# Bias rows from 128-row products, stick-breaking scores in row halves, latent scores in three passes, and a merged transfer at the opening of a decoder layer

### What is the reference?

```python
h = rms_norm(x, g_mix)                       # x 512 x 1024, float32
c_q, c_kv, k_r, sb_q, sb_k, sb_v, gate_a, gate_b = split(h @ w_in)
q  = rms_norm(c_q, g_q_lat) @ w_uq           # 8 heads, 64 + 32 rotary
kv = rms_norm(c_kv, g_kv_lat) @ w_ukv        # latent rank 128
o_a = softmax_attention(q, kv, rope(k_r))    # causal
z = einsum('qhd,khd->hqk', sb_q, sb_k) / 8   # 8 heads of 64
o_b = stick_breaking(z) @ sb_v
merged = sigmoid(gate_a + b_gate[0]) * (o_a @ w_a) + sigmoid(gate_b + b_gate[1]) * (o_b @ w_b)
x = x + merged @ w_o
x = x + cross_attention(rms_norm(x, g_x), rms_norm(mem, g_mem)) @ w_xo
x = x + (silu(hf @ w_gate) * (hf @ w_up)) @ w_down     # hf = rms_norm(x, g_ffn)
return rms_norm(x, g_final)
```

### What does the change do?

The bias comes as 8 rows of 256 on 8 partitions of a tile that is otherwise zero, is split into a rounded part and a rest, and is multiplied by 128-row selectors (`side_rows`) made from the identity: 8 products of 128 x 128 by 256 columns, with two products of ones behind them. The stick-breaking scores, 16 products against block-diagonal queries, become 32 products of 64 rows by 64 columns, alternating the two row halves of the array and two banks. The latent scores use split numbers in three passes in place of one float32 product. The x and weight transfers of the third and fourth k tile become one each. The program has the same number of weight units in the same slots.

```diff
-X_CHUNKS = ((0, 1), (1, 2), (2, 3), (3, 4), (4, 6), (6, 8))
+X_CHUNKS = ((0, 1), (1, 2), (2, 4), (4, 6), (6, 8))
-V_PIECES = (((0, 1), (1, 2), (2, 3), (3, 4)), ((0, 2), (2, 4)))
+V_PIECES = (((0, 1), (1, 2), (2, 4)), ((0, 2), (2, 4)))
...
-                    sp_q.wait_ge(z_mm, NT)
+                    sp_q.wait_ge(z_mm, NT + 2)
...
-            pe.wait_ge(warm_ok, 1)
+            pe.wait_ge(fill_ok, 1)
             ones_products(WARM)
-            pe.wait_ge(bias_in, 16)
+            pe.wait_ge(bias_parts_ok, 2)
             for g in range(2):
-                for side in range(2):
-                    last = pe.matmul(ps[5 + g][side * OWN:(side + 1) * OWN, :], ones[0:1, 0:OWN], b_gate[:, 2 * g + side, :], start=True, stop=True)
+                for part in range(2):
+                    r = 2 * (2 * g + part)
+                    for n, row in enumerate((b_hi, b_lo)):
+                        last = pe.matmul(ps[5 + g][:, part * 256:(part + 1) * 256], side_rows[:, r:r + 2, :], row[:, :],
+                                         start=n == 0, stop=n == 1)
                 last.then_inc(bias_mm, 1)
+            ones_products(2)
...
-            pe.wait_ge(q_abs_ok, 1)
+            pe.wait_ge(q_lo_ok, 1)
...
-            pe.wait_ge(cn_t_ok, 1)
+            pe.wait_ge(cn_lo_ok, 1)
...
-                pe.matmul(ps[i][:, :], q_abs[:, tok(i)], cn_t[:, :], start=True, stop=False)
+                three(ps[i][:, :], q_hi[:, tok(i)], q_lo[:, tok(i)], cn_hi[:, :], cn_lo[:, :], True, False)
...
-            for t in (3, 2, 1, 0):
+            def score(t, i, side):
+
+                r = slice(side * OWN, (side + 1) * OWN)
+                return pe.matmul(ps[t][:, (2 * i + side) * OWN:(2 * i + side + 1) * OWN], sbk[r, i, tok(t)], sbq_diag[r, i, r],
+                                 start=side == t % 2 and i == 0, stop=True, skip_group_check=True)
+            for t in (3, 1):
                 for i in range(PAIRS):
-                    last = pe.matmul(ps[t][:, tok(i)], sbk[:, i, tok(t)], sbq_diag[:, i, :], start=i == 0, stop=True, skip_group_check=True)
+                    score(t, i, 1)
+                    last = score(t - 1, i, 0)
                 last.then_inc(z_mm, 1)
+            for n, t in enumerate((3, 1)):
+                pe.wait_ge(z_mm, n + 1)
+                for i in range(PAIRS):
+                    here, below = score(t, i, 0), score(t - 1, i, 1)
+                here.then_inc(z_mm, 1)
+                below.then_inc(z_mm, 1)
...
             act.dma_start(par[:, :], small).then_inc(small_in, 16)
-            act.dma_start(b_gate[:, :, :], bias).then_inc(bias_in, 16)
+            act.wait_ge(fill_ok, 2)
+            act.dma_start(b_gate[0:8, :], bias).then_inc(bias_in, 16)
...
             act.wait_ge(small_in, 16)
+            act.wait_ge(bias_in, 16)
+            act.activation(b_hi[:, :], b_gate[:, :], ACT.Copy).then_inc(bias_ok, 1)
             for k in range(KD):
...
-            dve.memset(ones[:, :], 1.0).then_inc(warm_ok, 1)
+            dve.memset(ones[:, :], 1.0).then_inc(fill_ok, 1)
+            dve.memset(b_gate[:, :], 0.0).then_inc(fill_ok, 1)
+            dve.wait_ge(pool_const, 1)
+            dve.tensor_copy(side_rows[:, :, :], ident[:, 0:8].unsqueeze(2).to_broadcast([P, 8, OWN])).then_inc(bias_parts_ok, 1)
+            dve.wait_ge(bias_ok, 1)
+            dve.tensor_tensor(b_lo[:, :], b_gate[:, :], fl(b_hi[:, :]), ALU.subtract).then_inc(bias_parts_ok, 1)
             dve.wait_ge(small_in, 16)
...
-                dve.wait_ge(z_mm, n + 1)
+                dve.wait_ge(z_mm, n + 3)
```

More of the change, by code:

```diff
@@ L148, in build @@
         spare_rows = [slot_m, slot_m + 2 * KB] + [at[0] + 2 * KB * n for n in range(4)]
-        b_gate = sb_at("b_gate", [1, 4, S], F32, at[0])
+        side_rows = sb_at("side_rows", [P, 8, OWN], F32R, at[0])
+        b_gate, b_hi, b_lo = (sb_at(n, [P, 256], dt, at[0] + 2 * KB + KB * i)
+                              for i, (n, dt) in enumerate((("b_gate", F32), ("b_hi", F32R), ("b_lo", F32R))))
         act_row.append(sb("act_row1", [P, S]))
@@ L161, in build @@
         c_raw = sb("c_raw", [P, NT, KVR + ROPE])
-        kr_tmp, kr_one, kr = sb("kr_tmp", [P, NT, ROPE]), sb("kr_one", [P, NT, ROPE]), sb("kr", [P, NT, PAIRS, ROPE])
-        cn_t, kr_t, q_abs = (sb(n, [P, S]) for n in ("cn_t", "kr_t", "q_abs"))
+        kr_tmp, kr_one = sb("kr_tmp", [P, NT, ROPE]), sb("kr_one", [P, NT, ROPE])
+        cn_lo = sb_at("cn_lo", [P, S], F32R, at[0])
+        kr = sb("kr", [P, NT, PAIRS, ROPE])
+        cn_hi, kr_t, q_hi = sb("cn_hi", [P, S], F32R), sb("kr_t", [P, S]), sb("q_hi", [P, S], F32R)
         q_rope = sb("q_rope", [P, 2, OWN])
+        q_lo = sb_at("q_lo", [P, S], F32R, at[0])
         q_diag = sb("q_diag", [P, PAIRS, P])
@@ L218, in build @@
         va_in = [[sem(f"va_in{s}{p}") for p in range(len(V_PIECES[s]) - 1)] for s in range(2)]
-        warm_ok, last_in = sem("warm_ok"), sem("last_in")
+        fill_ok, last_in = sem("fill_ok"), sem("last_in")
         small_in, xo_in, ukv_in, mem_in, y_out = map(sem, ("small_in", "xo_in", "ukv_in", "mem_in", "y_out"))
@@ L230, in build @@
             sem, ("qn_row_ok", "rope_row_ok", "nope_mm", "rope_mm", "q_diag_ok", "q_rope_ok"))
-        kt_mm, cn_t_ok, kr_t_ok, sbk_mm, sbk_ok, q_abs_mm, q_abs_ok = map(
-            sem, ("kt_mm", "cn_t_ok", "kr_t_ok", "sbk_mm", "sbk_ok", "q_abs_mm", "q_abs_ok"))
+        kt_mm, cn_hi_ok, cn_lo_ok, kr_t_ok, sbk_mm, sbk_ok, q_abs_mm, q_hi_ok, q_lo_ok = map(
+            sem, ("kt_mm", "cn_hi_ok", "cn_lo_ok", "kr_t_ok", "sbk_mm", "sbk_ok", "q_abs_mm", "q_hi_ok", "q_lo_ok"))
         sbq_row_ok, sbq_mm, sbq_ok = map(sem, ("sbq_row_ok", "sbq_mm", "sbq_ok"))
@@ L237, in build @@
         bias_in, bias_mm, bias_ok, g_ok, g_exp_ok = map(sem, ("bias_in", "bias_mm", "bias_ok", "g_ok", "g_exp_ok"))
+        bias_parts_ok = sem("bias_parts_ok")
         z_mm, z_ok, l_ok, sp_ok, sums_ok, w_mm, a_ok, pvb_mm, ob_ok = map(
@@ L337, in va_piece @@
                                stream[OFFS[s] + P * k0 * VC:OFFS[s] + P * k1 * VC].rearrange("(p c) -> p c", p=P)).then_inc(done, 16)
-            for k in range(4):
-                x_chunk(k)
-                va_piece(0, k)
+            for n in range(3):
+                x_chunk(n)
+                va_piece(0, n)
             for n in range(2):
-                x_chunk(4 + n)
+                x_chunk(3 + n)
                 va_piece(1, n)
@@ L838, in _ @@
             act.wait_ge(kt_mm, 1)
-            act.activation(cn_t[:, :], ps[0][:, :], ACT.Copy, scale=par[:, R_KV:R_KV + 1]).then_inc(cn_t_ok, 1)
+            act.activation(cn_hi[:, :], ps[0][:, :], ACT.Copy, scale=par[:, R_KV:R_KV + 1]).then_inc(cn_hi_ok, 1)
             split_hi(5, 0)
@@ L846, in _ @@
             act.wait_ge(q_abs_mm, 1)
-            act.activation(q_abs[:, :], ps[5][:, :], ACT.Copy).then_inc(q_abs_ok, 1)
+            act.activation(q_hi[:, :], ps[5][:, :], ACT.Copy).then_inc(q_hi_ok, 1)
             act.wait_ge(sbk_mm, 2)
@@ L1056, in gate_row @@
                 dve.wait_ge(unit_done, U_G[g] + 4)
-                dve.wait_ge(bias_ok, g + 1)
+                dve.wait_ge(bias_ok, g + 2)
                 dve.scalar_tensor_tensor(out=sig[:, g, :], in0=ps[4 + g][:, :], scalar=rs_own[:, :], in1=sig[:, g, :],
@@ L1105, in _ @@
             dve.tensor_copy(kr_t[:, :], ps[1][:, :]).then_inc(kr_t_ok, 1)
+            dve.wait_ge(cn_hi_ok, 1)
+            dve.scalar_tensor_tensor(out=cn_lo[:, :], in0=ps[0][:, :], scalar=par[:, R_KV:R_KV + 1], in1=fl(cn_hi[:, :]),
+                                     op0=ALU.mult, op1=ALU.subtract).then_inc(cn_lo_ok, 1)
             split_lo(5, 0)
@@ L1112, in _ @@
             diagonal(sbq_diag, 7, sbq_ok)
+            dve.wait_ge(q_hi_ok, 1)
+            dve.tensor_tensor(q_lo[:, :], ps[5][:, :], fl(q_hi[:, :]), ALU.subtract).then_inc(q_lo_ok, 1)
             def sigmoid(g):
@@ L1328 @@
     gains = [_np.asarray(g).reshape(-1, P).T for g in (g_mix, g_x, g_mem, g_ffn, g_final, g_q_lat)]
-    bias = _np.ascontiguousarray(_np.asarray(b_gate).reshape(2, 4, 2, P).transpose(0, 2, 1, 3)).reshape(1, 4, S)
+    bias = _np.ascontiguousarray(_np.asarray(b_gate).reshape(2, 4, 2, P).transpose(0, 2, 1, 3).reshape(2, 2, 2, 256).transpose(0, 2, 1, 3)).reshape(8, 256)
     spread = _np.broadcast_to
```

### What did one profiled run look like?

How to read it: one execution, slowest core, us unless ns; L and a number is a source line. 1 busy time by engine, 2 the same in 40 slices (tenths; PEclk the granted TensorE clock), 3 DMA queues, 4 the chain that set the end, 5 groups by cost and what they waited for, 6 DMA issues and landing times.

```text
span 233.1 us, 3550 instructions; the slowest of 8 cores (229.5 to 233.1 us)
## 1 busy us (share of the span) xinstructions
PE 223.9 (96%) x1456; PEld 149.8 (64%) x1456; DVE 111.5 (48%) x183; ACT 81.1 (35%) x156; POOL 18.9 (8%) x37
## 2 busy tenths in 40 slices
PE   8999999999999999999999999999999999999682
PEld 7599978997438833879857966784333333565361
DVE  3598682840653594667899133431341344250001
ACT  4697381803501370557964142131121101110001
POOL 4000006993000000000000000000000000000000
PEclk9999999999999999999999999999999999999999
DMA  6999999999999959999999999999999999999961
GB/s 147 295 312 334 343 340 326 305 288 329 333 295 329 356 159 347 319 295 336 344 347 337 343 340 340 350 342 353 340 346 340 311 309 344 332 343 332 357 245 46
DMA packets 12114, 73.02 MB, mean 313 GB/s; under 512 B 1473, under 2 KB 2241, under 8 KB 4161
## 3 DMA queue, kind: packets, MB, share of 16 engines
q1 hardware_dynamic: 11952, 72.75, 94.0%
q10 hardware_dynamic: 146, 0.05, 0.1%
HBM read 72.54 MB, written 0.26 MB: 312 GB/s over the span
## 4 chain that ended last, share of the span: by engine, by line
PE 90%; DMA 6%; DVE 1%; ACT 1%; issue 0%; DVEq 0%; ACTq 0%
PE ps L389 26%; PE ps L362 11%; PE ps L363 11%; PE ps L364 11%; PE ps L400 6%; DMA w_raw<-stream 6%; PE ps L727 4%; PE ps L372 2%; PE ps L431 2%; PE ps L453 2%; PE ps L575 2%; PE ps L460 2%; PE ps L595 2%; PE ps L589 1%; PE ps L635 1%; PE ps L693 1%
## 5 line engine op out<-in xcount | busy, mean ns | idle before, releaser
L389 PE MATMUL ps<-w_raw,h_f 128*64 128x512 f32 (+1 forms) x192 | 39.7, 561 | 0.0
L389 PEld LDWEIGHTS ps<-w_raw,h_f 128*64 128x64 f32 x192 | 13.0, 137 | 21.3 <-issue 19.7
L1005 DVE TENSOR_TENSOR w_lo<-w_raw,w_hi 128x336 fp32r<-128x336 f32 (+3 forms) x19 | 21.2, 1125 | 10.0 <-ACT w_hi L781 9.8
L727 PE MATMUL ps<-w_raw,f_t 128*64 128x256 f32 x176 | 20.5, 382 | 3.4 <-DMA w_raw<-stream 3.4
L362 PE MATMUL ps<-w_hi,h_hi 128*128 128x336 f32 x64 | 21.4, 334 | 0.0
L363 PE MATMUL ps<-w_lo,h_hi 128*128 128x336 f32 x64 | 21.1, 330 | 0.0
L364 PE MATMUL ps<-w_hi,h_lo 128*128 128x336 f32 x64 | 21.1, 329 | 0.0
L727 PEld LDWEIGHTS ps<-w_raw,f_t 128*64 128x64 f32 x176 | 13.0, 137 | 10.0 <-issue 5.3
L781 ACT ACTIVATE w_hi<-w_raw 128x336 fp32r<-128x336 f32 (+3 forms) x19 | 18.2, 973 | 1.4 <-DMA w_raw<-stream 1.2
L1257 DVE TENSOR_SCALAR f_s<-f_e 128x256 f32<-128x256 f32 (+1 forms) x6 | 1.7, 283 | 27.7 <-ACT f_e L949 27.7
L389 PE MATMUL ps<-w_raw,h_own 128*64 128x512 f32 x64 | 14.2, 595 | 0.0
(11 more groups left out here) (250 smaller groups left out, 394.0 us busy)
## 6 DMA issues: line engine op xcount, KB each, us to landing
w_raw<-stream SPq DMA_DIRECT2D x61, 1024.0 KB, 12.4
w_raw<-stream SPq DMA_DIRECT2D x2, 672.0 KB, 12.8
x_t<-x SPq DMA_DIRECT2D x4, 256.0 KB, 5.6
x_t<-x SPq DMA_DIRECT2D x2, 512.0 KB, 8.9
mem_t<-mem SPq DMA_DIRECT2D x1, 1024.0 KB, 16.0
w_raw<-stream SPq DMA_DIRECT2D x2, 512.0 KB, 12.5
w_raw<-stream SPq DMA_DIRECT2D x1, 768.0 KB, 7.2
w_raw<-stream SPq DMA_DIRECT2D x4, 168.0 KB, 5.9
```

Source lines behind the costliest of these rows:

```text
L389: last = pe.matmul(ps[bank][i * OWN:(i + 1) * OWN, 0:n], acts[:, k_first + kk, :], w[:, c:c + n], start=start and kk == 0, stop=stop and k ...
L727: return pe.matmul(ps[5 + part][side * OWN:(side + 1) * OWN, 0:256], f_t[:, first + kk, :], w_raw[SLOT[u]][:, c:c + 256], start=False, sto ...
L1005: dve.tensor_tensor(w_lo[SLOT[u]][:, part], w_raw[SLOT[u]][:, part], fl(w_hi[HI_SLOT[s]][:, part]), ALU.subtract).then_inc(lo_ok, 1)
```

### How fast was the old version?

| what | value |
|---|---|
| time, median of 3 runs | 235.35 us (234.15 to 236.69) |
| the profiled execution's own time | 234.78 us |
| its span, slowest core (all cores) | 233.1 us (229.5 to 233.1) |
| TensorE busy | 223.9 us (96%) |
| VectorE, ScalarE, GpSimd busy | 111.5, 81.1, 18.9 us |
| share of the main queue in 16 engines' span | 94.0% |
| chain that ended last | TensorE 90%, transfers 6%, VectorE 1%, ScalarE 1% |

### Faster or slower?

The kernel now needs 5.2% more time.

The changed kernel takes 247.4 us (median of 6 runs, 247.25 to 247.69) against 235.37 us (234.15 to 236.69): ratio 1.0519, 95% interval 1.0447 to 1.0591. Forecast were 232.7 us. Every execution of the changed kernel has the same form: some cores end at 229 to 233 us, the others at 244 to 246 us with a mean granted clock of 0.906 to 0.91.

What follows compares the result with a forecast made beforehand. TensorE and the weight stream were taken as close limits. Of 5 us gained on TensorE only the opening's 2.3 us counted, plus 0.3 us from the tail: 235.35 us down to about 232.7 us, range 230.6 to 234.9 us.

Steps and rivals of the forecast that it cites:

- TensorE gains in three places: Opening 2.3 us, latent scores 3.63 to about 2.7 us, stick-breaking scores 3.57 to about 1.8 us; together 5 us of TensorE.
- The opening: Kernel start: bias products from 3.68 to about 2.6 us, full speed earlier, value products ending at 24 instead of 26.3 us.
- The merged transfer: At the kernel's start: holds the third k tile back from 11.1 to about 12.3 us, and later tiles' splits follow.
- The latent scores: Score products of the latent part, in split numbers: from 3.63 to about 2.7 us.
- A gain on TensorE counts only as far as it closes gaps of the stream: Weight stream always busy from 123 to 205 us; the scores' later 2.7 us only lengthens waits in the last stage.
- The stretch from 60 to 89.5 us: Stream idle 3.2 us (11%), waiting for slots TensorE frees; the opening's 2.3 us was to close most of it.
- The strongest way to not faster: At the start, the bias chain delays the first k tiles and the merged transfer stalls TensorE; opening wins nothing, 235.5 us.

### Why was the prediction wrong?

**The main cause.** The change opens an idle gap of 1.6 us on TensorE at 121.5 us, in front of the second projection of the mixers, and behind that gap some pairs of cores fall to a granted clock of 0.81 for the rest of the kernel. That costs them 14 to 15 us: in one execution core 4 took 245.6 us and core 6 took 231.1 us. With seven products of ones in the gap and nothing else altered, the kernel took 237.04 us, 0.9944 of the kernel before beside it where that did not fall, with no fallen core in 10 executions; unfilled the ratio is 1.0519 and every execution has fallen cores. The reverse holds too: the kernel before with nothing but a gap of 2.0 us at that place took 248.43 us, and in 7 of its 11 executions cores had a mean clock of 0.898 to 0.909, where no core of the kernel before lay in 32.

**Why the gap is there.** The stick-breaking scores in row halves write two score tiles in turns, so the first is whole after 24 of 32 products, where it was whole after 4 of 16. VectorE began to mask the first tile 1.2 us after the products' start before (105.2 and 106.4 us) and 3.0 us after it now (102.1 and 105.1 us). The chain from there, softplus, sums, sigmoid and copies, ends in the tile that the second projection reads. Before, it was just in time; now it is 1.6 us late. With the scores alone put back to 128 rows the gap was gone, no core fell, and the kernel took 236.84 us.

**"TensorE gains in three places."** One of the three did not exist and one was mis-sized.
- The stick-breaking scores were to take 1.8 us in place of 3.57 us, as the two row halves of the array would run side by side. They take 3.72 us (102.10 to 105.82 us). This term of the sum failed. The halves do run side by side: their instructions start in pairs, 112 ns from pair to pair, and one row half alone also starts one every 112 ns. But instructions of 128 rows and 128 columns also follow each other at 112 ns, so that half the rows and half the columns made none of them shorter. What matters more is that the step looked at the products' own time alone and not at when the first tile is whole: it had no term for VectorE's later start, for the 1.6 us of idle TensorE at the chain's end, or for what such a gap does to the granted clock.
- The opening was to win 2.3 us, and on the core read, it did: the value products end at 23.8 us, not 26.3 us. But that core was a late one. In the same execution of the kernel before, the other seven had ended them between 22.9 and 24.0 us; after the change all are between 22.8 and 23.8 us. The late core ran its one-row bias products in 3.68 us (1.9 to 2.2 us on others) and its first value products at 280 ns each until 13.6 us, 153 ns each after that: the slow level, though its granted clock, recorded only from 13.7 us on, is printed as 1.00 there. Three other cores of before show 0.50 in stretches between 7 and 12 us, behind those bias products, and four show 1.00. No core shows it after the change, which evens this out and gains little where it was already well. The merged transfer had its price as forecast: on seven of eight cores TensorE stands idle for 0.2 to 1.3 us ahead of the third k tile. The page "TensorE: Matmul & The Clock Gate" of the Trainium skill (section "The HAM clock gate") says that the time at which the clock rises differs from run to run of one kernel. The trace shows such a difference from core to core of one execution (back at 1.00 at 10.8, 11.3, 11.5 and 13.7 us).
- The latent scores gained about what was forecast: with the opening the lead grew from 2.5 to 3.2 us, 0.7 us for them where 0.9 us were forecast.

**"A gain on TensorE counts only as far as it closes gaps of the stream."** This held. With the scores put back, TensorE waits 8.0 us for weights in the last stage, the down projection, where the kernel before, in another execution, waited 3.4 us, and the whole is only 0.35% faster. With the gap filled it is 0.56% faster. The stretch from 60 to 89.5 us, whose idle stream was to be won back for the most part, went on the core read only from a busy share of 0.89 to 0.92; over the eight cores it was 0.89 to 0.97 before and 0.91 to 0.97 after. The forecast of 1.1% was too high even without the fall. The likely reason is that the 2.3 us of the opening came from the one late core: it ended at 233.1 us and the next at 231.5 us, so that bringing it level with the others could win 1.6 us at most. No run took the opening alone.

**"The strongest way to not faster" was the opening, at 235.5 us.** The opening was not it. No term of the forecast was the granted clock: the profile before shows it at 0.9 or more in all 40 slices, and it was taken as a constant. It is a thing that the kernel's own shape can lose. The page "TensorE: Matmul & The Clock Gate" of the Trainium skill (section "The HAM clock gate", warning on the peak-current limiter) gives a 13/16 clock (1.95 GHz), which a die with three or more busy cores falls to and holds while the load lasts. The trace agrees on the level (0.81) and that it stays; it differs on the extent, since here pairs of cores fall while the other pair of the same die can keep 0.99, and on the condition, since with the gap closed, by the old scores or by products of ones, eight busy cores ran without such a fall in all 20 executions.

**What stays open.** On the 14 fallen cores of the profiled executions, the falls come 0.5 to 2.4 us after the dense split products of the memory keys begin, never in the gap itself or in the 3.6 us of half-width products between. That suggests that the step up in load matters as much as the gap, but no run changed what follows the gap. Nor is it shown why in the kernel before with a gap 4 of 11 executions escape, why in the one of them that was profiled five cores went to 0.50 behind the gap and three kept 1.00, or which length of gap is still harmless. And a closed gap at this place is no guarantee: the kernel before fell in 8 of 32 later executions, by an estimate from the mean clocks at another place, and no run looked at what brings that on.

### What carries over to other kernels?

Where all cores run TensorE without a break, the granted clock is a cost of the schedule: a gap of 1.6 us took 5% here, and seven products of ones in its place cost nothing. Look at the spans and clocks of all cores first, and at the place in the program where the clock falls, before any row of instruction times. When products are regrouped, ask when the first consumer's tile is whole, not only how long the group takes; take an opening's gain from all cores, not from the slowest alone; and before a product is cut into smaller ones, look in the trace for what one of the smaller kind takes.

### What did the runs show of the hardware that was not expected?

- A granted clock of 0.81 comes on pairs of cores (0 and 1, 2 and 3, 4 and 5, 6 and 7) and lasted to the end of the kernel; which pairs fall differs from execution to execution, the place in the program hardly does.
- Float32 instructions of 64 rows by 64 columns, alternating between the two row halves and between two banks, ran in pairs: 112 ns from pair to pair. One row half alone starts one every 112 ns too, and so do instructions of 128 rows by 128 columns. All three have a stationary tile of 128 columns.
- Done one row half at a time with waits between, the granted clock fell to 0.50 and the 32 products took 8.1 to 10.6 us.
- A gap of 2.0 us on TensorE was followed by a granted clock of 0.50 on five of eight cores of one execution (from 125.0 to 128.4 us on the slowest); a gap of 1.6 us was followed by it on no core of the three profiled executions that had one.
